# A two-layer streaming encoder on one core: the beginning, the decode attention's buffers, the prompt scores and the FFN's groups rearranged

### What is the reference?

```
x += 0.5 * swiglu(rmsnorm(x)) @ w_out          FFN 0, inner width 2816 (22 chunks of 128)
x += token_mix(rmsnorm(x))                     short convolution and pooling heads
x += cross_attend(rmsnorm(x), K, V)            4 heads of 256, 256 memory tokens
x += 0.5 * swiglu(rmsnorm(x)) @ w_out          FFN 1
```

### What does the change do?

Six things change together.

1. The groups are 6, 8, 8 chunks. Slots, ring positions and the skipped slot follow.
2. The beginning's work on ScalarE and VectorE is put into another order: form B21 and the split of block 1 ahead of the memory copies, the copy of product 0 before the negated forms, the squares between the other forms. The squares are kept in eight buffers (in the part of `H` that group 0 uses last), and TensorE sums them with 16 matmuls after product 3. In pair 0 some splits, copies and one `combine` stand elsewhere.
3. The fourth weight sum goes from the update of item 6 to the start of the next pair; the copies of layer 1's gains go from before FFN 0 of layer 1 into its first pair.
4. The decode blocks have buffers of their own: parts of `XF`, `F` and `H`'s neighbours that are free by then (`keys_at`, `values_at`), with a semaphore each. SP waits for the event that frees each of them.
5. The prompt's scores of head 2 are made before the values of head 3, a third probability buffer takes them, `finish` (the end of a head's softmax) is put before the next V item, and the splits in `LATE` stand one and two steps later.
6. `turn_output` of a round is put behind the next round's first two key transposes.

```
-GROUPS = (8, 8, 6)
+GROUPS = (6, 8, 8)
...
-             ("V", 1), ("S", 1), ("V", 2), ("V", 3), ("T", 0), ("T", 1), ("S", 2),
-             ("S", 3), ("O", 0), ("O", 1), ("T", 2), ("T", 3), ("O", 2), ("O", 3)]
-LATE = {("T", 2): ("V", 2), ("T", 3): ("V", 3)}
+             ("V", 1), ("S", 1), ("V", 2), ("S", 2), ("V", 3), ("T", 0), ("T", 1), ("S", 3),
+             ("O", 0), ("O", 1), ("T", 2), ("T", 3), ("O", 2), ("O", 3)]
+LATE = {("T", 3): ("V", 2), ("O", 2): ("V", 3)}
...
+        old_keys, old_scores, old_rows, old_out = XG[:, 0:4096], XG[:, 4096:8192], F[:, 9088:11136], Mf[:, 2560:4608]
+        keys_at = [old_keys[:, 0:2048], old_keys[:, 2048:4096], raw[:, 0, :], raw[:, 1, :],
+                   XG[:, 8192:10240], F[:, 0:2048], old_keys[:, 0:2048], old_keys[:, 2048:4096]]
+        values_at = [old_rows, old_out, old_scores[:, 0:2048], old_scores[:, 2048:4096],
+                     old_rows, old_out, XG[:, 8192:10240], F[:, 0:2048]]
```

On SP, in place of the loads through the halves of `raw`:

```
+                reached("stage_free", 4 * (l + 1) + 1)
+                values(l, 0)
+                reached("item_ready", done_value(l, I_ATT + A_S[3]))
+                for b in range(2):
+                    keys(l, b)
                 for u in range(2):
                     freed(u)
-                    cached(cache_k, l, u, u)
+                    keys(l, 2 + u)
+                reached("kv_clear", l + 1)
+                values(l, 1)
+                reached("item_ready", done_value(l, I_ATT + A_PV[3]))
+                for b in (4, 5):
+                    keys(l, b)
+                for b in (2, 3):
+                    values(l, b)
+                reached("k_turned", 16 * l + 4)
+                for b in (6, 7):
+                    keys(l, b)
+                for i in range(2):
+                    reached("raw_used", 8 * l + 1 + i)
+                    values(l, 4 + i)
+                reached("k_turned", 16 * l + 12)
+                for b in (6, 7):
+                    values(l, b)
```

On ScalarE in the beginning (ahead of it the four B21 forms, split 1, the memory copies and the gained values):

```
+            c.take("prod_ready")
+            middle(mid1, in_slots(0, 0)[0][0], 1)
+            split(2)
+            for k in range(4):
+                negated(k)
+                held_square(k)
+            split(3)
+            for k in range(4):
+                difference(k, G_FFN[0])
+                held_square(4 + k)
```

On VectorE in pair 0:

```
+                    weight_sums(h, 3)
                     split(h + 4)
                     third_form()
+                    split(h + 5)
                     late_forms(G_FFN[w])
                     last_values(G_FFN[w])
-                if first and n == 0:
-                    for m in range(KC):
-                        add_square(m, True)
-                combine(mid1, B, STEPS * n + 2, 3 * n + 1)
+                    combine(mid1, B, STEPS * n + 2, 3 * n + 1)
+                    last_form()
+                    combine(mid5, A, STEPS * n + 5, 3 * n + 3)
+                    split(h + 6)
+                    first_item(1)
+                    normed(mid1, 0, both)
```

On TensorE after product 3 of pair 0:

```
+                if n == 0:
+                    pe.wait_ge(S["x_sq"], KC)
+                    for b in range(2):
+                        for m in range(KC):
+                            last = mm(bank(slot_of(I_FFN[w]), b, 0, HT), onesd[:, :],
+                                      sq_held[m][:, b * HT:(b + 1) * HT], start=(m == 0), stop=(m == KC - 1))
+                    last.then_inc(S["item_ready"], 1)
```

On TensorE in the decode rounds:

```
-                    turn_keys(0)
-                    turn_keys(1)
+                    turn_keys(n + 1, 0)
+                    turn_keys(n + 1, 1)
+                    if n:
+                        turn_output()
```

More of the change, by code:

```diff
@@ L210, in program @@
         sq_forms = [last_res, mid2]
+        sq_held = [HS[:, (m + 4 + 4 * (m // 4)) * T:(m + 5 + 4 * (m // 4)) * T] for m in range(KC)]
         diff = [mid5[:, 0:HT], mid5[:, HT:T]]
@@ L369, in matrix_loads, with keys, values, reached @@
                         load(u, m[ds(l, 1), :, ds(i * 512 + u * 256, 256)])
[L371 to L375, removed]
+            def keys(l, b):
+                sp.dma_start(keys_at[b].rearrange("p (c d) -> p c d", c=2),
+                             cache_k[ds(l, 1), ds(b, 1), :, :, :].rearrange("a b (c p) h d -> p (a b c) (h d)", p=P))\
+                    .then_inc(S[f"keys_in{b}"], 16)
+            def values(l, b):
+                sp.dma_start(values_at[b].rearrange("p (c d) -> p c d", c=2),
+                             cache_v[ds(l, 1), ds(b, 1), :, :, :].rearrange("a b (c p) h d -> p (a b c) (h d)", p=P))\
+                    .then_inc(S[f"values_in{b}"], 16)
+            def reached(name, value):
+                sp.wait_ge(S[name], value)
+                c.settle()
             for l in range(0, DEPTH):
@@ L615, in _, with held_square @@
                 gained(k, G_FFN[0])
[L616 to L623, removed]
+            def held_square(m):
+                c.own()
+                nc.scalar.activation(sq_held[m], xT[:, m, :], ACT.Square).then_inc(S["x_sq"], 1)
+                c.did("x_sq")
             def middle(out, s, seen):
@@ L719, in ffn @@
                 h = l * H_LAYER + (H_FFN0, H_FFN1)[w]
-                A, B, C = in_slots(w)
                 for g, k in enumerate(GROUPS):
+                    A, B, C = in_slots(w, g)
+                    if g == 1 and l and not w:
+                        c.take("par_ready")
                     for i in range(0, k // 2):
@@ L1013, in difference, with second_value, negated, mixed_values @@
                 form_lo(F_N1, k, diff[k % 2], gain(gcol, k))
-            def second_half(k, gcol):
+            def second_value(k, gcol):
+                form_lo(F_B21, k, xT[:, 4 + k, 0:HT], gain(gcol, 4 + k))
+            def negated(k):
+                form_lo(F_N2, k, value(F_T4, k), -1.0)
+            def mixed_values(k, gcol):
                 m = 4 + k
@@ L1024, in second_half @@
                                                in1=value(F_T3, k), op0=ALU.mult, op1=ALU.add).then_inc(s, 1)
-                form_lo(F_B21, k, xT[:, m, 0:HT], gain(gcol, m))
-                form_lo(F_N2, k, value(F_T4, k), -1.0)
+            def second_half(k, gcol):
+                mixed_values(k, gcol)
+                second_value(k, gcol)
+                negated(k)
             def forms_of(m, gcol):
@@ L1121, in _ @@
             split(0)
-            weight_sums(0, 0, 1, 2)
+            weight_sums(0, 0)
+            for k in range(4):
+                second_value(k, G_FFN[0])
+            split(1)
+            weight_sums(0, 1, 2)
             dve.wait_ge(S["mem_copied"], 2)
@@ L1126, in _ @@
             c.note("item_done", 2)
[L1127 to L1133 removed]
+            mixed_values(0, G_FFN[0])
+            for k in range(1, 4):
+                mixed_values(k, G_FFN[0])
+                negated(k - 1)
+                if k == 1:
+                    split(2)
+            differ(0)
+            differ(1)
+            negated(3)
+            split(3)
+            for k in range(4):
                 difference(k, G_FFN[0])
[L1135 to L1136 removed]
+                if k < 2:
+                    differ(k + 2)
+            c.note("x_sq", KC)
             dve.wait_ge(S["counts_made"], PS)
@@ L1769, in pair @@
                 product(2, h + 2, A, False, ready[2])
-                if first:
+                if first and n:
                     norm_item(I_FFN[w])
```

229 lines of the change are left out of this document (116 added, 113 removed).

### What did one profiled run look like?

One profiled execution on the slowest core, in us unless ns is written; L12 is line 12 of the kernel. 1 busy time (PEld: TensorE's weight loads), 2 busy tenths in 40 slices (PEclk: granted clock), 3 DMA queues, 4 the chain that ended last, 5 costly groups with the idle time before them and its releaser, 6 DMA issues.

```text
span 2696.4 us, 43401 instructions
## 1 busy us (share of the span) xinstructions
PE 2575.6 (96%) x17691; PEld 2523.5 (94%) x17691; DVE 1827.5 (68%) x2274; ACT 1139.8 (42%) x1509; POOL 57.3 (2%) x116
## 2 busy tenths in 40 slices
PE   4999999999997999999979999999999889999998
PEld 4999999999985999999979999999999679999998
DVE  7767768764462786776888586777545548858675
ACT  5534435423353553443555252453234535525242
POOL 1000000010000000000000000001100000000000
PEclk7999999999998999999989999999999889999999
DMA  2222313222247122232213222232224442322222
GB/s 103 79 95 63 107 52 102 81 81 79 87 134 249 48 79 94 63 110 63 79 48 95 79 79 95 64 112 73 79 65 143 153 172 63 95 79 73 85 75 83
DMA packets 212936, 246.26 MB, mean 91 GB/s; under 512 B 7318, under 2 KB 201586, under 8 KB 212738
## 3 DMA queue, kind: packets, MB, share of 16 engines
q1 hardware_dynamic: 206688, 234.38, 27.1%
q0 software_dynamic: 3728, 5.35, 0.6%
q10 hardware_dynamic: 2322, 3.77, 0.4%
HBM read 236.02 MB, written 7.44 MB: 90 GB/s over the span
## 4 chain that ended last, share of the span: by engine, by line
PE 78%; DVE 13%; ACT 4%; DMA 2%; issue 1%; DVEq 0%; ACTq 0%; SPq 0%
PE psum L1651 44%; PE psum L1742 31%; DVE W L957 4%; DVE raw L968 2%; PE psum L1687 2%; ACT W L486 1%; DMA raw<-in_cache_mem_k 1%; DMA raw<-in_cache_mem_v 1%; DVE F L1153 1%; ACT XF L504 1%; DVE F L1160 1%; DVE xT L1263 1%; DVE F L1168 1%; DVE F L968 1%; DVE H L1175 1%
## 5 line engine op out<-in xcount | busy, mean ns | idle before, releaser
L1742 PE MATMUL psum<-XF,W 128*128 128x320 f32 x7392 | 1110.5, 313 | 44.2 <-ACT F L631 19.1
L1742 PEld LDWEIGHTS psum<-XF,W 128*128 128x128 f32 x7392 | 1102.5, 191 | 50.5 <-ACT F L631 20.5
L1651 PE MATMUL psum<-H,W 128*128 128x320 f32 x5760 | 849.9, 309 | 2.8 <-DVE H L1594 2.8
L1651 PEld LDWEIGHTS psum<-H,W 128*128 128x128 f32 x5760 | 847.0, 188 | 5.0 <-DVE H L1594 3.2
L486 ACT ACTIVATE W<-raw 128x1024 fp32r<-128x1024 f32 x472 | 500.8, 1061 | 525.5 <-DVE F L1076 346.4
L957 DVE TENSOR_TENSOR W<-raw,W 128x1024 fp32r<-128x1024 f32 x472 | 578.4, 1226 | 124.5 <-ACT W L486 90.9
L1651 PE MATMUL psum<-XF,W 128*128 128x320 f32 x2304 | 343.0, 310 | 0.0
L1651 PEld LDWEIGHTS psum<-XF,W 128*128 128x128 f32 x2304 | 338.6, 188 | 0.8
L1076 DVE TENSOR_TENSOR F<-psum,rstd 128x640 f32<-128x640 f32 x88 | 72.6, 825 | 222.8 <-PE psum L1651 206.7
L577 ACT ACTIVATE H<-F 128x320 fp32r<-128x320 f32 (+1 forms) x192 | 95.0, 495 | 237.3 <-DVE F L1168 183.8
L968 DVE TENSOR_TENSOR raw<-raw 128x1024 f32<-128x1024 f32 x132 | 161.8, 1225 | 7.6
(11 more groups left out here) (143 smaller groups left out, 1387.6 us busy)
## 6 DMA issues: line engine op xcount, KB each, us to landing
raw<-in_ffn_w_in SPq DMA_DIRECT2D x176, 512.0 KB, 4.8
raw<-in_ffn_w_out SPq DMA_DIRECT2D x32, 1024.0 KB, 5.1
raw<-in_mix_w_in SPq DMA_DIRECT2D x16, 1024.0 KB, 5.4
raw<-in_xattn_wkv SPq DMA_DIRECT2D x16, 1024.0 KB, 5.4
raw<-in_cache_mem_k SPq DMA_DIRECT2D x16, 1024.0 KB, 4.9
raw<-in_cache_mem_v SPq DMA_DIRECT2D x16, 1024.0 KB, 4.9
raw<-in_ffn_w_out SPq DMA_DIRECT2D x16, 768.0 KB, 4.5
raw<-in_mix_w_out SPq DMA_DIRECT2D x8, 1024.0 KB, 5.1
```

The source lines that it names most:

```text
L1651: last = mm(out, lhs(a, o), rhs(b, o), start=(k == 0 and n == 0), stop=(k == K - 1 and n == 2))
L1742: last = mm(bank(out, e, 0, HT), w_half(a, h)[:, e * 4 + k, :], form(FORMS[s])[:, b, k, :], start=(start and k == 0 and n == 0), stop=(k = ...
```

### What were the times without the change?

| what | value |
|---|---|
| median of 3 runs | 2697.96 us (2694.48 to 2698.34) |
| the profiled execution's own time | 2698.22 us |
| its span, first to last instruction | 2696.4 us |
| TensorE busy | 2575.6 us, 96% |
| VectorE busy | 1827.5 us, 68% |
| ScalarE busy | 1139.8 us, 42% |
| mean granted clock of TensorE | 0.977 |
| loads of SP's queue | 234.38 MB, 27.1% of 16 DMA engines |

### What did the forecast say?

TensorE was taken as dense over most of the span, so only stretches with holes could give time, with VectorE the bound in the beginning. From 2698.2 us, -13 - 14 - 39 + 4 = -62 gave 2636, range 2618 to 2664.

### Faster or slower?

Run time went down by 2.2%.

The changed kernel takes 2636.64 us, the median of 4 runs (2634.03 to 2638.65), against 2697.08 for the kernel before on the same chip: a ratio of 0.9777, 95% interval 0.976 to 0.9794. The prediction said 2636, range 2618 to 2664. The profiled execution took 2637.03, its span is 2635.2 (before: 2696.4), so there are 61.2 us to place.

The account below looks back on a forecast made before the run.

Parts of the forecast that it names:

- Beginning, -13: Start of the kernel: reordered ScalarE and VectorE work and mean squares on TensorE gain 13 us.
- Rival 1: In the beginning the norm stays at the low clock, gain 10.8 us, time 2638; chance 0.08.
- Change of layer, -14: Change of layer: 8 chunks in the last group cut 50.4 us to 36.5, gain 14, bounds 8 and 15.
- Moving the gain copies behind split 6: Change of layer: six short copies go where VectorE waits 3.25 us; worth nothing, 1.2 without that cover.
- Last groups, +4: Last group of each of four FFNs: a fourth pair adds a VectorE lag of 1.0, loss 4 us.
- Rival 3: Last groups: VectorE's lag and the low clock after it cost 24 us in place of 4, time 2656; chance 0.12.
- Decode, -39: Decode attention: waits for loads, copy and prompt part go and the clock recovers, 19.3 us per layer, 39 for both.
- The copy's 2.4: Decode: the next keys' transposes cover the copy ahead of the output transposes, 2.4 us gained per layer.
- The prompt part's 2.5: Prompt part of the attention: earlier scores of head 2 shorten waits in the last output items, 2.5 us per layer.
- The clock's 5: Decode: with the holes closed TensorE's low clock mostly goes, 5 us gained per layer, between 0 and 7.
- Rivals 2 and 4: Decode loads: rival 2, at mean bandwidth they stay the bound, time 2654, chance 0.14; rival 4 has its own line.
- rival 4: Decode: loads run one after another, the decode gains nothing, 2675; chance 0.04 for slower, 0.04 for within 0.2%.

Follow-up runs that it names:

- the last two of the further versions: Changed kernel with early inverse norm plus VectorE's combine before split 6 in three later FFNs: 2634.1 us; changed kernel with head 2's transposes one place earlier: 2638.61 us.

### Why was the prediction right, and where not?

The time came out within 1 us, but in part by luck: some terms did so by errors that cancel.

- *Beginning, -13: measured -12.9.* The schedule of VectorE held: product 1 at 30.7, measured 29.62 with an earlier start; norm 8.3, measured 54.44 - 46.07 = 8.4, all at 2.4 GHz; pair 1's product 1 at 74.3, measured 74.61. But product 0 stood 1.1 earlier, so from product 0 the schedule was 1.4 short (51.3, measured 52.7): its own gain was 14.3, and the 13 was set lower for a low clock that did not come. That the figures meet to 0.1 is luck. Rival 1 did not come. The rule of the Trainium skill (TensorE: Matmul & The Clock Gate, Part 1), as the prediction applied it to these products, did not decide here; the kernel with VectorE's norm shows the low clock after 5.39 us of idle TensorE. The rival's price, 3.5, was not run; but the serial sum that both used, norm and then ScalarE, hides that a shorter norm brings only 0.7.
- *Change of layer, -14: measured -13.3, the cause partly wrong.* The step that failed is the term "Moving the gain copies behind split 6", put at nothing. The copies and the sum were priced in their new places only, not in the old ones, where ScalarE's whole queue waited 2.53 us for the copies: the two moves gave 3.0. The groups gave 10.3 for their 14, inside the bounds of 8 to 15: the 36.5 that they were to reach was read from the start of FFN 1, which has no gain copies ahead of it, so that sum had the 3.0 in it unseen.
- *Last groups, +4: measured +3.1.* One wait more per FFN, 0.77 four times (0.76 to 0.78). Rival 3 did not come.
- *Decode, -39: measured -36.7, the split wrong.* The projection stands 60.8 and 63.4 us after the last prompt scores, where about 60 was forecast. But the terms were added as if they were independent. The load waits covered VectorE's copy and the chain of the softmax, so without the early loads the new orders gain nothing (144.1 and 143.6 for 143.3 and 141.4), and without part 6 the early loads lose 15 of what they bring (attentions of 131.9 and 131.1). The copy's 2.4 for each layer was its price with cover; without it part 6 is worth 9.2 in layer 0 and 5.8 in layer 1. The prompt part's 2.5 is given back before the first scores. The clock's 5 was fair, though no run has it apart: at 0.85 and 63 us, 19 us were at the low clock; at 0.97 and 0.93 it is 6% and 14% of 49 and 48 us, 3 and 7.
- *Rivals 2 and 4.* The loads queued and ran at 376 to 416 GB/s in every window of 2 us from 796 to 826, so neither came. Run one by one, they made the time 2685.7, 11 more than rival 4's 2675, still faster than before.
- *Range.* The best bounds of all terms add up to 2626.9 (2698.2 - 14.3 - 15 - 44 + 2), so the 2624 at the lower end does not follow from them.

### What carries over to other kernels?

A wait that a change removes may have been the cover of the next one: price the next wait with the first taken away, not by its row. When an instruction is moved, ask first who waited for it in the old place, on every engine. And where VectorE has little idle time up to the next point at which TensorE waits for it, as in the last two of the further versions, moving an item within its queue only gave the wait another name.

### What did the runs show of the hardware?

A load of 1 MB took 4.8 to 5.2 us from issue to landing alone and 4.9 in pairs. With many queued, most blocks of the first decode part landed 9.0 to 14.2 us after their issue (medians by buffer), but its mean was 322 GB/s, about 3.3 us for each block (before: 256, 4.1). The Trainium skill (SBUF — State Buffer, The DMA setup-cost knee) gives each transfer a fixed cost of about 2 us beside its bytes; its fit would make 4.4 of 1 MB, an estimate. The trace's single load is 0.4 to 0.8 above that.

Nearly the same waits were followed by either clock. In the kernel with groups 8, 8, 6 TensorE waited 1.13, 1.85 and 2.24 us at the turn from pair 0 to pair 1, in the changed kernel 1.13, 1.84 and 2.25; windows of 2 us of the one and then of the other:

```profile
74.00:76.00 2.00, 0.89 (x3) 0.92 (x4) 1.79 (x3) 1.55 (x3) 0.00 (x0) 0.78 0.00 0
76.00:78.00 2.00, 2.00 (x9) 2.00 (x9) 1.86 (x3) 1.79 (x3) 0.00 (x0) 0.50 0.00 0
```

```profile
74.00:76.00 2.00, 1.39 (x9) 1.43 (x10) 1.79 (x3) 1.57 (x3) 0.00 (x0) 1.00 0.00 0
76.00:78.00 2.00, 2.00 (x16) 2.00 (x15) 1.86 (x3) 1.85 (x3) 0.00 (x0) 1.00 0.00 0
```

Its first group took 1.5 us more for it (72.18 for 480 matmuls, where the same stretch of its three later FFNs takes 70.63 to 70.71). The attention of layer 1 differed by 3 us between kernels that had the same work there: 125.3 in the changed kernel, 122.3 in the one with the weight sum and the gain copies back, with clocks of 0.93 and 1.00 in its decode. Why the clock fell in one and not in the other stays open; differences of this size can't be priced from one profile.
